# Local attention with keys in blocks of 128 instead of 64, and values by token kept in two alignments

## What was changed

Keys of local tasks are taken in blocks of 128, as in latent attention. A chunk with 192 keys has blocks of 128 and 64, where it had three of 64; the first chunk still has one block of 64; the second has one of 128 (two of 64 before); the sample task has 128 and 32 (64, 64 and 32 before). Bands start at any multiple of 64, so the values by token are kept in 10 tiles that start at even and at odd multiples of 64. ScalarE copies a task with a whole and a partial block in two instructions.

```diff
+V_TILES = [(0, P), (P, P), (2 * P, P), (3 * P, P), (4 * P, P), (C, P), (C + P, P), (C + 2 * P, P),
+           (5 * P, DEC), (C + 3 * P, C)]
+V_AT = {first: i for i, (first, _) in enumerate(V_TILES)}
...
-        v64 = in_hb("swa_v_by_token", [C, 11, P], 4 * 2 * 4 * TOK)
+        v_tok = in_hb("swa_v_by_token", [P, len(V_TILES), P], 4 * 2 * 4 * TOK)
...
-                size = C if kind == "swa" else P
+                size = P
...
-                parts = [(0, len(bl), size)] if bl[-1][1] == size else [(0, len(bl) - 1, size), (len(bl) - 1, 1, bl[-1][1])]
+                whole = sum(n == size for _, n in bl)
+                parts = [(0, whole, size)] if whole else []
+                if whole < len(bl):
+                    parts.append((whole, 1, bl[-1][1]))
...
-                        mark(act.activation(v64[l][:, 4 * j:4 * j + 4, :], pp[0:C, j, :].rearrange("p (b c) -> p b c", b=4),
+                        mark(act.activation(v_tok[l][:, 4 * j:4 * j + 4, :], pp[:, j, :].rearrange("p (b c) -> p b c", b=4),
                                             ACT.Copy), vturned)
                     else:
-                        act.activation(v64[l][:, 8:10, :], pp[0:C, 2, 0:2 * P].rearrange("p (b c) -> p b c", b=2), ACT.Copy)
-                        mark(act.activation(v64[l][0:DEC, 10, :], pp[0:DEC, 2, 2 * P:3 * P], ACT.Copy), vturned)
+                        act.activation(v_tok[l][0:DEC, 8, :], pp[0:DEC, 2, 0:P], ACT.Copy)
+                        mark(act.activation(v_tok[l][0:C, 9, :], pp[0:C, 2, P:2 * P], ACT.Copy), vturned)
...
-                for b, (k0, n) in enumerate(blocks(keys, C if kind == "swa" else P)):
+                for b, (k0, n) in enumerate(blocks(keys, P)):
                     ins = pe.transpose(pp[0:n, 2, b * P:b * P + rows], probs(t)[0:rows, k0:k0 + n], ident[0:rows, 0:rows])
...
-                bl = blocks(keys, C if kind == "swa" else P)
+                bl = blocks(keys, P)
...
-                            v_ = v64[l][0:n, first_key // C + b, h * C:(h + 1) * C]
+                            v_ = v_tok[l][0:n, V_AT[first_key + k0], h * C:(h + 1) * C]
...
-                    for b in range(4 * j, min(4 * j + 4, 11)):
-                        n = min(C, SWK - b * C)
-                        ins = pe.transpose(pp[0:n, j, (b % 4) * P:(b % 4 + 1) * P], sv[:, b * C:b * C + n], ident)
+                    for b, (k0, n) in enumerate(V_TILES[4 * j:4 * j + 4]):
+                        ins = pe.transpose(pp[0:n, j, b * P:(b + 1) * P], sv[:, k0:k0 + n], ident)
```

## The computation

```python
if is_prompt:
    n = t // CHUNK                      # 8 chunks of 64
    nb = WINDOW // CHUNK                # 2 chunks back
    k_band = jnp.concatenate([kp[:, j:j + n] for j in range(nb + 1)], axis=2)
    v_band = jnp.concatenate([vp[:, j:j + n] for j in range(nb + 1)], axis=2)
    o_b = sink_attention(qc, k_band, v_band, swa_sinks, key_pos >= 0)
else:
    k_all = jnp.concatenate([swa_kbuf, k_b], axis=1)   # 128 + 32 keys
    v_all = jnp.concatenate([swa_vbuf, v_b], axis=1)
    o_b = sink_attention(qc, k_all[:, None], v_all[:, None], swa_sinks, None)

def sink_attention(q, k, v, sinks, valid):
    s = jnp.einsum('bnqgrd,bnkgd->bngrqk', q, k) * (d ** -0.5)
    ...
    e = jnp.exp(s - m)
    probs = e / (jnp.sum(e, axis=-1, keepdims=True) + jnp.exp(sink - m))
    return jnp.einsum('bngrqk,bnkgd->bnqgrd', probs, v)
```

## The kernel as it stood

| what | before |
|---|---|
| time, median of 3 | 1542.1 us |
| profiled execution, its own time | 1542.11 us |
| its span in the trace | 1540.3 us |
| TensorE (PE) busy | 1508.1 us (98%), 14202 matmul records |
| VectorE / ScalarE / GpSimd busy | 997.4 / 710.2 / 832.9 us |
| mean granted TensorE clock | 0.998 |
| transposes of probabilities, both layers | 200, of which 96 in local attention |
| value matmul records, both layers | 192 local, 208 latent |
| chain that ended last, share of PE | 82% |

### Its profile

How to read it: one execution, slowest core, us unless ns; L and a number is a source line. 1 busy time by engine, 2 the same in 40 slices (tenths; PEclk the granted TensorE clock), 3 DMA queues, 4 the chain that set the end, 5 groups by cost and what they waited for, 6 DMA issues and landing times.

```text
span 1540.3 us, 33894 instructions
## 1 busy us (share of the span) xinstructions
PE 1508.1 (98%) x14202; PEld 1430.6 (93%) x14202; DVE 997.4 (65%) x1674; ACT 710.2 (46%) x1280; POOL 832.9 (54%) x468
## 2 busy tenths in 40 slices
PE   7999999999999999999999999999999999999997
PEld 6999888899999999999998998888999999999996
DVE  7865535547848668586688654464487594766955
ACT  6621445535434344445455224464454443434553
POOL 4354112265866849578643541114659476694973
PEclk9999999999999999999999999999999999999999
DMA  6211011332241412322322110214323224142132
GB/s 207 80 46 43 21 53 42 53 131 83 83 137 54 135 59 94 99 69 100 106 79 70 43 44 15 59 46 71 126 80 105 88 81 139 45 135 69 42 96 86
DMA packets 45129, 123.81 MB, mean 80 GB/s; under 512 B 10993, under 2 KB 15857, under 8 KB 44721
## 3 DMA queue, kind: packets, MB, share of 16 engines
q1 hardware_dynamic: 44688, 119.86, 25.8%
q10 hardware_dynamic: 288, 1.78, 0.3%
HBM read 117.86 MB, written 3.76 MB: 79 GB/s over the span
## 4 chain that ended last, share of the span: by engine, by line
PE 82%; DVE 10%; ACT 3%; POOL 2%; issue 2%; DMA 1%; SPq 0%; DVEq 0%; ACTq 0%; POOLq 0%
PE psum_p L1821 39%; PE psum_t L1878 19%; PE psum_p L1894 6%; PE psum_t L1930 6%; DVE conv_out L1350 2%; PE psum_p L2089 2%; PE psum_t L2060 2%; PE psum_p L2069 2%; PE psum_p L1857 1%; POOL w_rest L811 1%; PE psum_t L2053 1%; PE psum_t L1914 1%; PE psum_p L1914 1%; DVE mla_q L1380 1%; PE psum_p L1923 1%
## 5 line engine op out<-in xcount | busy, mean ns | idle before, releaser
L1821 PE MATMUL psum_p<-hidden,w_high 128*128 128x272 f32 x3680 | 619.2, 290 | 2.6 <-POOL w_rest L799 1.1
L1821 PEld LDWEIGHTS psum_p<-hidden,w_high 128*128 128x128 f32 x3680 | 519.8, 188 | 8.4 <-POOL w_rest L799 3.1
L799 POOL TENSOR_TENSOR w_rest<-raw,w_high 128x1024 fp32r<-128x1024 f32 x110 | 268.8, 2447 | 383.7 <-ACT w_high L928 383.7
L1821 PE MATMUL psum_p<-hidden,w_rest 128*128 128x272 f32 x1840 | 379.9, 288 | 0.0
L1821 PEld LDWEIGHTS psum_p<-hidden,w_rest 128*128 128x128 f32 x1840 | 288.4, 188 | 0.0
L811 POOL TENSOR_TENSOR w_rest<-w_sums,w_high 128x512 fp32r<-128x512 f32 x128 | 208.1, 1651 | 93.2 <-DVE w_sums L1603 55.2
L928 ACT ACTIVATE w_high<-raw 128x1024 fp32r<-128x1024 f32 x112 | 117.9, 1055 | 149.6 <-PE psum_p L1821 101.5
L1878 PE MATMUL psum_t<-hidden_split_a,w_high 128*128 128x272 f32 x896 | 178.7, 290 | 2.1 <-issue 1.0
L1878 PE MATMUL psum_t<-hidden_split_b,w_high 128*128 128x272 f32 x896 | 176.9, 288 | 0.4 <-DVE hidden_split_b L1619 0.4
L1878 PEld LDWEIGHTS psum_t<-hidden_split_a,w_high 128*128 128x128 f32 x896 | 140.0, 188 | 5.8 <-issue 4.7
L1878 PEld LDWEIGHTS psum_t<-hidden_split_b,w_high 128*128 128x128 f32 x896 | 140.3, 188 | 0.8 <-DVE hidden_split_b L1619 0.8
(11 more groups left out here) (307 smaller groups left out, 2627.9 us busy)
## 6 DMA issues: line engine op xcount, KB each, us to landing
raw<-w_units SPq DMA_DIRECT2D x146, 512.0 KB, 3.6
raw_more<-w_units SPq DMA_DIRECT2D x64, 512.0 KB, 3.6
x<-x_t SPq DMA_DIRECT2D x8, 272.0 KB, 6.1
y_t<-y SPq DMA_DIRECT2D x8, 272.0 KB, 2.2
constants<-consts ACTq DMA_DIRECT2D x1, 1088.0 KB, 8.9
ple_in<-p_t SPq DMA_DIRECT2D x2, 544.0 KB, 12.1
constants<-consts SPq DMA_DIRECT2D x1, 1088.0 KB, 5.5
constants<-consts ACTq DMA_DIRECT2D x1, 649.5 KB, 5.6
```

What stands on the lines that cost most here:

```text
L799: mark(pool.tensor_tensor(wlo_at(l, s, 2), raw_at(l, u), whi_at(l, s, 2).bitcast(F32), ALU.subtract), lo_done)
L1821: ins = pe.matmul(pp[:, 2 * b + h, 0:HALF], w(l, s, 2)[:, cols(k)], rhs[:, k, part, h * HALF:(h + 1) * HALF], start=(n == 0 and z == 0), s ...
```

## Measured

About level: a run takes 0.27% less time than it did.

The changed kernel takes 1538.32 us (median of 13 runs, 1537.73 to 1540.87), the kernel before 1542.59 us (median of 13, 1541.92 to 1544.47). The ratio is 0.9973, 95% interval [0.9966, 0.9981]: 4.3 us, or 0.27%, faster, where 7.1 us were forecast and 1538.0 us was the upper end of the range.

What follows compares the result with a forecast made beforehand. TensorE was taken as the bound: 16 pairs at 0.44 us (7.0) plus 0.2 us for value transposes made 7.2 us off 1542.1, predicting 1535.0 us, 8 times in 10 between 1532.3 and 1538.0.

Steps and rivals of the forecast that it cites:

- the 7 us that the count of instructions promised: Local attention, both layers: 16 task pairs at 0.44 us save 7.0 us; with 0.2 us for value transposes, 7.2 us.
- That TensorE is the bound and that ScalarE's additional copies do not matter: Mixed stage: TensorE busy 20.00 of 20 us; ScalarE has slack, so its extra copy instructions count nothing.
- That VectorE is busy half of the time or less: Stretches of the mixed stage from either layer: VectorE, like ScalarE, busy about half of the time or less.
- That contracting over 128 keys is not dearer than over 64: Value matmuls: eight latent records with 128 rows last 0.66 us, close to 0.58 us for eight local ones.
- That the values of every pair get shorter by the difference of twelve records and eight of one shape, 0.80 - 0.58 = 0.22 us: Value matmuls of each local pair: four records fewer, 0.80 us down to 0.58, saving 0.22 us.
- That a transpose less saves 0.11 us: Transposes in each local task: three take 0.45 us, two 0.34, so one fewer saves 0.11 us.
- That a part of the saving may be lost near the start of the stage: Near the start of the stage, where TensorE waits for VectorE's chain, part of the saving may be lost; no size given.
- That the sample chunk's pair saves as much as another: The sample chunk's pair was counted among the 8 pairs per layer, each saving 0.44 us.
- The two value transposes that are gone: Values by token: one transpose fewer in each layer, 2 x 0.11 = 0.2 us more saved.
- That the shorter stage shifts VectorE's steps against GpSimd's and loses time so: Strongest way to end slower: eight more 1.90 us VectorE steps on the chain add 12.8 us, ending at 1547.7 us.

## Review

### Why the prediction was right in its direction and wrong in its size

**The main cause.** The kernel became 4.3 us faster (1542.59 to 1538.32 us, ratio 0.9973 [0.9966, 0.9981]) because TensorE, the bound of the mixed stage, has fewer transposes and value matmuls there: the stretch from the first transpose of probabilities to the first latent value matmul went from 66.98 to 65.13 us in each layer, 3.7 us in both. It is not the 7 us that the count of instructions promised. The largest part of what is missing, 1.8 us, is that mixing blocks of 128 and 64 keys puts a change of the array's shape into the value sum of every 192-key pair. There TensorE's weight loads stand still for 0.17 us with nothing to wait for, and the group of 8 records takes 0.73 us, not 0.58. With the same sum made of 128 rows throughout (zeros in the upper 64) it took 0.59 us, and the stretch shrank by another 0.89 us in each layer. Most of the rest is that a transpose less saves 0.08 and not 0.11 us, and that the sample chunk's pair saves 0.15 and not 0.44 us.

**That TensorE is the bound and that ScalarE's additional copies do not matter: right.** In the stretches looked at it is busy 20.00 of 20 us before and after; ScalarE went from 9.54 to 9.84 us in 200 to 220 us. That VectorE is busy half of the time or less was misread: in 980 to 1000 us it was 12.04 of 20 us. Nothing came of it.

**That contracting over 128 keys is not dearer than over 64: right.** In the second chunk, where a 128-key block replaced two of 64 and no shape changes, four records take 0.37 us where eight took 0.58, and eight 128-row records take 0.59, like eight 64-row ones.

**That the values of every pair get shorter by the difference of twelve records and eight of one shape, 0.80 - 0.58 = 0.22 us: the step that failed.** The prediction read the price of four records from groups of one shape and used it for a group of two shapes. The groups of one shape are 0.37, 0.58 and 0.80 us for 4, 8 and 12 records that take the two column halves (the two groups' 64 output partitions) in turn: about 0.15 us once and 0.21 us for each four. A group with 128 rows and then 64 pays the 0.15 twice, 2 x 0.37 = 0.74, as measured. So a 192-key pair saves 0.07 us in its values, not 0.22. Six pairs in a layer, two layers: 12 x 0.15 = 1.8 us of the sum. With the same eight records in the order 128, 64, 128, 64 rows the 0.17 us of idle loads stood at each of the three changes. The kernel then took 1547.76 us and the group 1.44 us; only about 0.30 of the 0.71 us more are the two added changes, as that order also takes one column half after the other, so that their records no longer run side by side.

The Trainium skill, on the page TensorEngine Tiling (Array Packing), section Key Properties, says that a change of the tiling mode, as opposed to a move to another tile of the same mode, drains TensorE. The trace agrees, with 0.17 us ahead of each such load here and none between the two column halves of one mode. The Trainium skill, on the same page, section Restrictions, says that column tiling rules out the transpose of 32-bit floats; by that, two transposes with 128 rows are of one mode whatever their columns, and the run with all transposes 128 wide agrees: 0.37 us for two, as with 128 and 64.

**That a transpose less saves 0.11 us: slightly too much.** Three took 0.45 us on the chain, two of the new shapes take 0.37, not the 0.34 of two narrow ones: 0.08 saved. One wide transpose takes 0.26 us alone where two narrow ones took 0.34. Over 7 pairs and both layers, 28 tasks, that is 28 x 0.03 = 0.8 us.

**That a part of the saving may be lost near the start of the stage: right, and small.** From 186.9 to 190.7 us the chain runs through VectorE's steps, and the first of the second chunk's two transpose groups (187.7 us) is worked off beside them, so its 0.08 us are lost in each layer.

**That the sample chunk's pair saves as much as another: wrong.** Its matmuls stream 64 columns, not 128, and it had a 32-row remainder, and so a change of shape, before already. Its values went from 0.64 to 0.53 us and each of its two transpose groups from 0.28 to 0.26: 0.15 us, not 0.44.

**The account for one layer.** Six 192-key pairs save 2 x 0.08 + 0.07 = 0.23 us each; one transpose group among them, which follows a latent score, saves 0.03 more (0.33 to 0.22). The second chunk's pair saves 0.08 + 0.21 = 0.29, the sample pair 0.15. Together 1.85 us, and the stretch shrank by 66.98 - 65.13 = 1.85. The other 0.6 us of the span's 4.3 lies outside these stretches, 0.5 of it between the first layer's and the second's; where it comes from stays open. The two value transposes that are gone did not bring their 0.2 us in the first layer: the first transpose of probabilities starts at 181.97 us, and at 181.92 before.

**That the shorter stage shifts VectorE's steps against GpSimd's and loses time so: did not happen.** VectorE's step of 1.90 us at 188.73 us takes 1.90 us after as well, at 188.78, and TensorE's waits for that step sum to 0.9 us, 0.8 before.

**The range** of 1532.3 to 1538.0 us was too narrow for an error that repeats in every pair, and the median fell 0.3 us outside. The start of the sum, 1542.1 us, was the median of three runs; that of 13 was 1542.59 us. This 0.5 us alone would have moved the median into the range, but not the gain, 4.3 us, near the 7.1 that the sum gave.

### What to carry to other kernels

Price a group of small matmuls as a fixed part for each series of one tile shape plus a part for each record, and count the series that a change makes, not only the records: here a remainder of 64 rows cost as much as three more records of 128 columns (0.15 against 0.05 us each, with the column halves in turn). If the remainder is summed beside full blocks, filling it up with zeros to the full shape can make the group faster than the exact size (0.59 against 0.73 us here, and 0.89 us less in each layer's stretch; of the whole kernel's time the gain, 1.0 us, is not clear of the noise). Before a price per record is taken from the trace, check that the group it comes from has the same shapes in the same order as the one that will run.

### What the runs showed of the hardware that was not expected

- The idle time at a change of shape is the same in both directions and for two or four records before it: 0.17 us in the load queue, at 128 to 64 rows and at 64 to 128.
- Matmuls with 64 output partitions run side by side in the two column halves: their records start 0.005 to 0.007 us apart when the halves are taken in turn, and mostly 0.11 us apart within a half. Half by half, 12 records took 1.07 us and not 0.80, as the second half started 0.28 us after the first, while 8 records took 0.59 and 0.58 us. Done so throughout local attention, this alone made the kernel before 4.7 us slower (1546.71 against 1542.0 us), more than the change had brought (4.3 us).
- A matmul of 32-bit floats over 128 rows, half of them zero, costs no more than the exact one over 64: the value group of 8 records took 0.59 us with 128 rows everywhere, and 0.58 us with 64.
